# Split products in branch joining and output projection, a slot list by one-hot products, a weighted sum on TensorE, fewer operations per RWKV unit

**Trace summary.** The page is one execution under the profiler, slowest core; times in us unless marked ns, Lnnn a source line. Parts: engine busy times, 40 slices in busy tenths (PEclk is TensorE's granted clock), DMA queues, the critical chain, the costliest instruction groups (busy, mean ns, idle before and its releaser), DMA issues. The chain is left out here.

```text
span 2462.3 us, 56232 instructions
## 1 busy us (share of the span) xinstructions
PE 2069.9 (84%) x24073; PEld 1700.9 (69%) x24073; DVE 993.0 (40%) x2195; ACT 640.6 (26%) x1571; POOL 518.1 (21%) x638
## 2 busy tenths in 40 slices
PE   8899999888569963989989898899996399999940
PEld 8788888768446843989979797454454288788830
DVE  1566444246754425546546454421334000010036
ACT  2301112246445432334424232100111011111111
POOL 0000000008400027545746311111000300000012
PEclk9999999988878975999989899899997699999975
DMA  5233333214224242121111100333211499999944
GB/s 241 69 107 104 121 111 111 104 44 155 64 98 149 82 153 72 38 53 47 34 54 38 24 5 18 112 110 97 73 55 43 168 358 356 355 354 352 363 165 170
DMA packets 112789, 321.80 MB, mean 131 GB/s; under 512 B 19208, under 2 KB 65856, under 8 KB 101056
## 3 DMA queue, kind: packets, MB, share of 16 engines
q1 hardware_dynamic: 79392, 241.60, 27.7%
q0 software_dynamic: 11504, 42.00, 5.0%
q10 hardware_dynamic: 21680, 35.13, 4.2%
HBM read 252.26 MB, written 66.44 MB: 129 GB/s over the span
## 5 line engine op out<-in xcount | busy, mean ns | idle before, releaser
L2606 PEld LDWEIGHTS f_pab<-f_xt,f_w 128*128 128x128 f32 x2240 | 257.0, 193 | 17.4 <-issue 17.4
L2606 PE MATMUL f_pab<-f_xt,f_w 128*128 128x128 f32 x2240 | 257.3, 276 | 0.8 <-ACT f_xt L2636 0.8
L308 PE MATMUL b_ps<-b_h_hi,b_w_lo 128*128 128x512 f32 (+1 forms) x672 | 239.8, 357 | 8.3 <-DVE b_h_lo L382 8.3
L308 PE MATMUL b_ps<-b_h_lo,b_w_hi 128*128 128x512 f32 (+1 forms) x672 | 239.0, 356 | 0.0
L308 PE MATMUL b_ps<-b_h_hi,b_w_hi 128*128 128x512 f32 (+1 forms) x672 | 238.6, 355 | 0.0
L308 PEld LDWEIGHTS b_ps<-b_h_hi,b_w_lo 128*128 128x128 f32 x672 | 128.2, 191 | 26.1 <-issue 8.5
L308 PEld LDWEIGHTS b_ps<-b_h_hi,b_w_hi 128*128 128x128 f32 x672 | 128.1, 191 | 17.7
L308 PEld LDWEIGHTS b_ps<-b_h_lo,b_w_hi 128*128 128x128 f32 x672 | 128.2, 191 | 17.1
L2198 PE MATMUL e_pp<-y,e_wp 128*128 128x512 f32 (+1 forms) x384 | 137.7, 521 | 0.0
L1964 DVE TENSOR_TENSOR q_zz<-d_two_i,q_pn 128x128 f32<-128x128 f32 x400 | 100.1, 283 | 92.5 <-PE q_pn L1817 91.4
L2621 PE MATMUL f_po<-f_w,f_act 128*128 128x512 f32 x280 | 129.0, 603 | 3.8 <-issue 1.0
(11 more groups left out here) (458 smaller groups left out, 4365.0 us busy)
## 6 DMA issues: line engine op xcount, KB each, us to landing
f_w<-in_w SPq DMA_DIRECT2D x35, 2048.0 KB, 9.6
f_w<-in_w SPq DMA_DIRECT2D x35, 1024.0 KB, 9.8
ys_scratch<-f_out ACTq DMA_DIRECT2D x35, 512.0 KB, 9.0
b_wmod<-in_w_mod ACTq DMA_DIRECT2D x16, 1024.0 KB, 6.3
w_first<-in_w_in SPq DMA_DIRECT2D x14, 1024.0 KB, 4.8
sig_scratch<-b_stage POOLq DMA_DIRECT2D x20, 640.0 KB, 3.2
c_bc<-row_scratch SPq DMA_DIRECT2D x20, 512.0 KB, 3.7
su_scratch<-d_stage SPq DMA_DIRECT2D x16, 640.0 KB, 2.9
```

The source lines that it names most:

```text
L308: mm = pe.matmul(ps[j % 2][:, n, 0:width], rounded(wt[:, j // 2, k, (j % 2) * P:(j % 2 + 1) * P]), rounded(ht[:, k, first:first + width]), ...
L2606: mm = pe.matmul(pab[:, b, w, f * P:(f + 1) * P], w13[:, b, w, k, f * P:(f + 1) * P], xt[:, b, k], start=(k == 0), stop=(k == KD - 1))
```

**Starting point.**

- time, median of 3 runs: 2464.93 us
- the profiled execution's own time: 2463.85 us
- its span in the trace: 2462.3 us
- PE busy / DVE / ACT / POOL: 2069.9 / 993.0 / 640.6 / 518.1 us
- input projection, 83 to 484 us: PE busy 400.5 of 401.0 us, granted clock 0.99
- operands of the first pair of heads, about 900 to 963 us: (granted clock 0.66 over 900 to 1000 us)
- scan, 1000 to 1545 us: PE busy 488.7 of 545 us, granted clock 0.95
- joining, first items from 1571.9, start of its block 1553.4 us: PE busy 137.0 of 137 us over 1572 to 1709, clock 1.00
- output projection, about 1713 to 1889 us: PE busy 153.4 of 155 us over 1720 to 1875, clock 1.00
- routing and start of the experts, 1875 to 1953 us: PE busy 14.2 of 78 us, clock 0.51
- experts, 1953 to 2365 us: PE busy 408.2 of 412 us, clock 1.00, DMA share 0.93
- final sum, 2365 to 2462 us: DVE busy 60.5 of 97 us, DMA share 0.48

**Reference program.**

```python
def rwkv7_mix(xa, S0, p):
    ...
    for d in range(2):
        w = -jax.nn.softplus(-(p['rwkv_w0'][d] + jnp.tanh(xw @ p['rwkv_w1'][d]) @ p['rwkv_w2'][d])) - 0.5
        decay = jnp.exp(-jnp.exp(w)).reshape(hs)
        a = jax.nn.sigmoid(p['rwkv_a0'][d] + (xi @ p['rwkv_a1'][d]) @ p['rwkv_a2'][d])
        kd = (k * (1.0 + (a - 1.0) * p['rwkv_k_a'])).reshape(hs)
        y, S = rwkv7_scan(r, decay, kd, v, -kk, kk * a.reshape(hs), S0[:, d], reverse=(d == 1))
    ...
def hier_moe(h, p):
    ...
    top_p, top_i = lax.top_k(jax.nn.softmax(e_logits, axis=-1), EXPERT_TOP_K)      # 2 of 16 experts
    top_w = g_w * top_p / jnp.sum(top_p, axis=-1, keepdims=True)
    expert_id = g_sel[:, None] * EXPERTS_PER_GROUP + top_i
    ...
    act = jax.nn.silu(a) * b * combine[..., None]
    return jnp.einsum('nef,efd->nd', act, p['moe_w2'])

def trunk_layer(x, mod, s_rwkv, s_C, s_n, s_m, rows, p):
    shift1, scale1, gate1, shift2, scale2, gate2 = jnp.split(mod[:, None, :], 6, axis=-1)
    ...
    merged = jax.nn.sigmoid(ga) * (ya @ p['rwkv_w_proj']) + jax.nn.sigmoid(gb) * (yb @ p['mlstm_w_proj'])
    x = x + gate1 * (merged @ p['w_out'])
    h = rmsnorm(x, p['norm2_g']) * (1 + scale2) + shift2
    x = x + gate2 * hier_moe(h, p)
    return x, s_rwkv, s_C, s_n, s_m
# then one rmsnorm with final_norm_g over all tokens
```

**Change tried.** The joining and the output projection get split products of three fp32r parts as the input projection has them; ScalarE makes the high parts and VectorE the low ones, the output projection's weights arrive in sixteen slices through two buffers, and the modulation rows, which 16 products had spread over the partitions, are now written to DRAM once and read back by broadcasts. In the output projection the transposed tile has one buffer, and the router products of tile t - 2 stand ahead of the projection of tile t. The routing gets the slot list as 20 accumulated products of one-hot matrices. The final sum weighs and adds the two rows by products with diagonal matrices, VectorE keeps the gate and the residual, and each tile has its own gather buffer. Per RWKV unit, the shifted sum and its exponential are gone (the a side reads the exponential of the sum one column over, and ScalarE copies the edge column), and the first step of the keys moves from GpSimd to ScalarE; for the first pair of heads the b side moves from GpSimd to VectorE and two exponentials move to PSUM.

```diff
-    def shift(self, pool, k):
-
-        pool.wait_ge(self.cum_set, k + 1)
-        self.wait_sa(pool, k)
+    def key_part(self, act, k):
+
+        self.wait_sa(act, k)
         if k >= 2:
-            pool.wait_ge(self.a_set, k - 1)
-        pool.tensor_tensor(self.sx[:, k % 2], self.cum[:, k % 2], self.sa[:, k % 2, 0], ALU.subtract).then_inc(self.sx_set, 1)
-
-    def shifted_exp(self, act, k):
-        act.wait_ge(self.sx_set, k + 1)
-        act.activation(self.sx[:, k % 2], self.sx[:, k % 2], ACT.Exp, scale=-DECAY_C).then_inc(self.ex_set, 1)
+            act.wait_ge(self.k_set, k - 1)
+            act.wait_ge(self.kds_set, k // 2)
+        act.activation(self.kd[:, k % 2], self.sa[:, k % 2, 1], ACT.Identity, bias=self.c.one_less_ka[:, self.p:self.p + 1],
+                       scale=self.vec("rwkv_k_a")).then_inc(self.kd_part, 1)
+
+    def edge(self, act, k):
+
+        b, d = divmod(k, 2)
+        at = 0 if d == 0 else RC - 1
+        act.wait_ge(self.kn_set, b + 1)
+        act.activation(self.out(self.ar, k, 0)[:, :, at], self.chunked(self.kn[:, :])[:, :, at], ACT.Copy).then_inc(self.edge_set, 1)
 
     def keys(self, pool, k):
...
 
     def a_side(self, engine, k):
+        d = k % 2
+        to, of = (slice(1, RC), slice(0, RC - 1)) if d == 0 else (slice(0, RC - 1), slice(1, RC))
         engine.wait_ge(self.kn_set, k // 2 + 1)
-        engine.wait_ge(self.ex_set, k + 1)
-        engine.tensor_tensor(self.out(self.ar, k, 0), self.chunked(self.kn[:, :]), self.chunked(self.sx[:, k % 2]), ALU.mult).then_inc(self.a_set, 1)
+        engine.wait_ge(self.eneg_set, k + 1)
+        engine.tensor_tensor(self.out(self.ar, k, 0)[:, :, to], self.chunked(self.kn[:, :])[:, :, to],
+                             self.chunked(self.eneg[:, d])[:, :, of], ALU.mult).then_inc(self.a_set, 1)
 
     def b_side(self, engine, k):
...
@@ -1619,6 +1627,7 @@
                     u.ends(dve, k - 1)
                     u.r_side(dve, k - 1)
                     u.a_side(dve, k - 1)
+                    u.b_side(dve, k - 1)
                     u.k_side(dve, k - 1)
                     if k % 2 == 0:
                         u.bonus_source(dve, k // 2 - 1)
@@ -1629,17 +1638,16 @@
         @block.scalar
         def _(act):
             for k in range(UNITS):
+                u.key_part(act, k)
                 u.exps(act, k)
-                u.shifted_exp(act, k)
+                u.edge(act, k)
 
         @block.gpsimd
         def _(pool):
             for k in range(UNITS):
-                u.shift(pool, k)
                 u.keys(pool, k)
                 if k % 2 == 1:
                     u.key_sum(pool, k // 2)
-                u.b_side(pool, k)
 
         @block.tensor
         def _(pe):
...
-                        mm = pe.matmul(pp[:, n % 2, x, 0:width], wp[:, x, k, f * P:(f + 1) * P], c.y[:, 4 * x + k, first:first + width],
-                                       start=(k == 0), stop=(k == 3))
+                        for i, (wt, yt) in enumerate(((w_lo, y_hi), (w_hi, y_lo), (w_hi, y_hi))):
+                            mm = pe.matmul(pp[:, n % 2, x, 0:width], rounded(wt[:, f % 2, x, k]), rounded(yt[:, 4 * x + k, first:first + width]),
+                                           start=(k == 0 and i == 0), stop=(k == 3 and i == 2))
                 mm.then_inc(ready, 1)
 
         @block.vector
         def _(dve):
...
+            def w_rest(f):
+                dve.wait_ge(w_hi_set, f + 1)
+                dve.tensor_tensor(rounded(w_lo[:, f % 2]), w[:, f % 3], w_hi[:, f % 2], ALU.subtract).then_inc(w_split, 1)
+
+            def y_rest(m):
+                first, width = BLOCKS[m]
+                dve.wait_ge(y_hi_set, m + 1)
+                dve.tensor_tensor(rounded(y_lo[:, :, first:first + width]), c.y[:, :, first:first + width],
+                                  y_hi[:, :, first:first + width], ALU.subtract).then_inc(y_split, 1)
+            w_rest(0)
+            y_rest(0)
+            for r, (name, at) in enumerate(REPS):
+                for s in range(2):
+                    src = c.gain[:, 1, :, s] if at is None else c.mod[:, at:at + 8, s]
+                    dve.tensor_copy(cols_of[:, 8 * (2 * r + s):8 * (2 * r + s) + 8], src).then_inc(gathered, 1)
+            y_rest(1)
+            y_rest(2)
+            w_rest(1)
             for n, (f, m) in enumerate(items):
                 first, width = BLOCKS[m]
                 out = merged[:, f, first:first + width]
                 dve.wait_ge(ready, n + 1)
...
+            def w_high(f):
+                act.wait_ge(w_in[f % 3], 16 * (f // 3 + 1))
+                if f >= 2:
+                    act.wait_ge(ready, 3 * (f - 2) + 3)
+                act.activation(rounded(w_hi[:, f % 2]), w[:, f % 3], ACT.Copy).then_inc(w_hi_set, 1)
+
+            def y_high(m):
+                first, width = BLOCKS[m]
+                act.activation(rounded(y_hi[:, :, first:first + width]), c.y[:, :, first:first + width], ACT.Copy).then_inc(y_hi_set, 1)
+            y_high(0)
+            w_high(0)
+            y_high(1)
+            y_high(2)
+            act.wait_ge(rows_turned, 1)
+            act.activation(turned_rows, pr[0:64, 0:P], ACT.Copy).then_inc(rows_set, 1)
+            for f in range(1, KD):
+                w_high(f)
...
+            for n, (half, k) in enumerate(slices):
+                if n >= 2:
+                    sp.wait_ge(wo_split, n - 1)
+                sp.dma_start(wo[:, n % 2], io["w_out"][:, k, 512 * half:512 * half + 512]).then_inc(wo_in[n % 2], 16)
+                if n == 1:
+                    for s in range(2):
+                        for r in range(3):
+                            sp.dma_start(rep[:, r, s], c.mod_rows[2 * r + s].partition_broadcast(P)).then_inc(rep_in, 16)
+                if n == 3:
+                    load_x(0)
+                    sp.dma_start(wr[:, :, :], io["w_router"]).then_inc(r_in, 16)
+                    sp.dma_start(br, io["b_router"].partition_broadcast(P)).then_inc(r_in, 16)
+                    load_x(1)
+                    load_x(2)
             for t in range(TILES):
-                if t >= 2:
-                    sp.wait_ge(x2_set, 2 * t - 2)
-                sp.dma_start(x[:, t % 2], io["x"][t * P:(t + 1) * P, :]).then_inc(x_in[t % 2], 16)
-                if t >= 1:
-                    store(sp, t - 1)
-            store(sp, TILES - 1)
...
-                        mm = pe.matmul(po[:, n % 2], merged[:, k, t * P:(t + 1) * P], wo[half][:, k],
-                                       start=(k == 0), stop=(k == KD - 1))
+                        if t == 0:
+                            pe.wait_ge(wo_split, KD * half + k + 1)
+                        for i, (mt, wt) in enumerate(((m_lo, wo_hi), (m_hi, wo_lo), (m_hi, wo_hi))):
+                            mm = pe.matmul(po[:, n % 2], rounded(mt[:, t % 2, k]), rounded(wt[:, half, k]),
+                                           start=(k == 0 and i == 0), stop=(k == KD - 1 and i == 2))
                     mm.then_inc(projected, 1)
...
             for t in range(TILES + 2):
+                if t >= 2:
+                    logits(t - 2)
                 if t < TILES:
                     project(t)
                 if 1 <= t < TILES + 1:
                     turn(t - 1)
-                if t >= 2:
-                    logits(t - 2)
 
         @block.vector
         def _(dve):
...
+                if t + 2 < TILES:
+                    m_rest(t + 2)
                 dve.wait_ge(squared, t + 1)
                 dve.tensor_scalar(stat[:, 1, t:t + 1], stat[:, 0, t:t + 1], 1.0 / D, NORM_EPS, ALU.mult, ALU.add).then_inc(var_set, 1)
                 dve.wait_ge(std_set, t + 1)
                 own.did(dve.reciprocal(stat[:, 3, t:t + 1], stat[:, 2, t:t + 1]))
                 own.settle()
+                own.did(dve.scalar_tensor_tensor(xh[:, t % 3], x2, stat[:, 3, t:t + 1], rep[:, 2, s], ALU.mult, ALU.mult))
+                own.settle()
+                dve.tensor_tensor(xh[:, t % 3], xh[:, t % 3], rep[:, 1, s], ALU.add).then_inc(h2_set, 1)
                 if t >= 2:
-                    dve.wait_ge(h2_stored[t % 2], 16 * (t // 2))
-                    dve.wait_ge(turned, 2 * (t - 1))
-                own.did(dve.scalar_tensor_tensor(h2[:, t % 2], x2, stat[:, 3, t:t + 1],
-                                                 c.rep[:, 2, s], ALU.mult, ALU.mult))
-                own.settle()
-                dve.tensor_tensor(h2[:, t % 2], h2[:, t % 2], c.rep[:, 1, s], ALU.add).then_inc(h2_set, 1)
-                if t >= 2:
-                    logit(dve, t - 2)
+                    logit(t - 2)
             for t in range(TILES - 2, TILES):
-                logit(dve, t)
...
+            m_high(0)
+            for n in range(len(slices)):
+                wo_high(n)
+                if n == KD - 1:
+                    m_high(1)
             for t in range(TILES):
                 act.wait_ge(x2_set, 2 * t + 2)
                 if t >= 1:
```

(147 more changed lines are left out.)

188 lines of the change are left out of this document (101 added, 87 removed).

**Outcome.** Run time stayed within half a per cent, down by 0.29%.

The changed kernel takes 2458.51 us (median of 11 runs, 2451.68 to 2463.44), against 2464.93 us before. The ratio is 0.9971, with a 95% interval of 0.996 to 0.9983: faster by 0.3%, which is less than the 0.5% from which the forecast counts a kernel as faster. The profiled execution after has a span of 2456.7 us, 5.6 us less than before. That small number is the difference of two large ones, as the stages show: 97.8 us gained in four stages, 92.2 us lost in four others. Each boundary is the first instruction of the stage's block in the timeline.

The account below looks back on a forecast made before the run. It took TensorE to bound joining and output projection, a serial chain the routing, VectorE and gathers the final sum. Terms -26 + 65 - 22 - 30 - 4 gave -17 us; it predicted 2450 us, 2415 to 2486.

Parts of the forecast that it names:

- The gap in each tile: Output projection: TensorE waits about 5 us per tile for ScalarE's copies, the clock falls, about 22 us a tile instead of 16.4.
- that stage's term: Output projection: about 22 us a tile instead of 16.4, and 65 us more for the stage, fill included.
- the fill: Output projection: weights come through two buffers and share a queue with broadcasts, estimated at 45 us to fill.
- The joining: Joining of the branches: products fall from 137 to about 115 us, 10 us of splitting replaces 17 of spreading; 26 us off.
- The routing: Routing: 20 scatters with read-back are 31 us of chain, compares and products take about 9; 22 us off.
- The final sum: Final sum: VectorE sheds 20.3 us of weighing, and most of 27.3 us of gather waits goes; 30 us off.
- The RWKV units: Changes in the RWKV units: perhaps 4 us off.
- The way to be slower: Output projection: TensorE at half clock through most of each projection, 5 us more in eight tiles, 40 us; time 2488 us.

**Why the prediction named the parts and missed the sum.**

The forecast was 2450 us, 15 us faster, with a range of 2415 to 2486 us. The measured 2458.5 us lies inside the range, but the gain of 6.4 us is less than half of the forecast one. The main cause of the outcome is one stage: the output projection got 82.3 us longer (176.7 to 259.0 us) and gave back most of what joining, routing, final sum and the first operands had gained (34.7 + 19.1 + 30.1 + 13.9 = 97.8 us). In it the decisive part is where the router products stand. With them moved behind the projection again, and with the second buffer for the transposed tile that this order needs, the stage took 181.7 us and the kernel 2382.56 us, 3.4% below the kernel before.

- **The gap in each tile was forecast, and is what the runs show.** The prediction said that the router products now stand between the transposes and the next projection and need ScalarE's copies, which wait behind two splitting steps; about 5 us of gap and a lower clock, 22 us a tile. Measured were 5.8 us and 23.8 us a tile, against 16.4 before and 13.6 with the order put back. The difference of 10.2 us is made of the wait (5.8 us), the router products (3.6 us instead of 1.9) and about twelve products of the projection that start 0.43 us apart instead of 0.23 (2.4 us): 9.9 us.
- **The step that failed is the size of that stage's term.** The prediction added 65 us for it. Its 5.6 us more in a tile (22 against 16.4), taken for eight tiles, make 45 of them and leave 20 for the fill, the time until the weights are in and the first tile is out. The measured 82.3 us are 52 us from the first store of a normed tile to the tenth (194.8 us, 143.1 before) and 32 us from the start of the stage to the first store (55.9 us, 23.9 before), less 1 us behind them. In a tile the wait was 0.8 us longer than forecast and the products and the clock a little dearer, 23.8 us instead of 22. The larger miss is the fill: its length was near the estimate of 45 us (the first tile's products end 47.5 us in), but the old kernel had its first tile after 17.4 us, so that 20 us for the difference was too little. What the prediction left out is that the old kernel had loaded half of the projection's weights during the joining. This one term missed by 17 us; the joining gave 9 us more than forecast, and the small terms moved the sum by 3 us, so that a forecast gain of 17 us (written down as 15) became 5.6 us between the two traces.
- **It was not the split products.** With this stage back on f32 products, its weights loaded straight to their place and the new order kept, a tile took 23.7 us, the same, and the kernel 2449.88 us in one run. Split products shorten a projection by 3 us even in the slow order (13.5 against 16.4 us). The splitting steps took 2.1 us of that back by lengthening the wait from 3.7 to 5.8 us, and the router products, at the lower clock throughout, 0.9 us.
- **The fill.** The prediction named as its causes the two buffers for the weight slices and the queue shared with the broadcasts. The first store came 32 us later than before the change. With neither the two buffers nor any splitting it still came 17.8 us later (41.7 against 23.9 us), and TensorE waited 18.2 us for weights in that trace: the kernel before had issued the load of half of them at 1635.39 us, in the joining, and the change issues all of them inside the stage, with 3 MB of broadcasts. No run put that early load back, so this share is read from traces and not shown by a run of its own. With the broadcasts on another queue the kernel took 0.9969 of the time before the change, against 0.9971 with them where they were, and the first store came 1.5 us sooner: the order in the queue hardly matters. The page "DMA: Bandwidth & Descriptors" of the Trainium skill, section "Issuing engines are not separate DMA queues", says that DMAs started by different engines run on the same 16 DMA engines and interleave; the trace of that kernel agrees, as ScalarE's waits for the weights added up to 31.3 us instead of 32.8. The other 14.2 us of the fill go with the two buffers and the splitting together; that the buffers' round trips are what counts there is a reading of the timeline (twelve slices in 23.9 us), as more buffers alone weren't tried.
- **The joining** was forecast at -26 us and gave -34.7: the products took 112 us, not 115, and they began 9.6 us sooner in the stage, where the forecast had 7 (10 us of preparation for 17 of spreading rows). Its own two parts, 22 and 7 us, add up to 29, not to the 26 that it wrote, so 3 us of the miss are a slip of the sum.
- **The routing** was forecast at -22 us and gave -19.1: from the slot numbers to the list it took 12.7 us instead of 30.9, where the forecast had 9. **The final sum** came as forecast (-30, measured -30.1).
- **The RWKV units** were given 4 us. The operands of the first heads gained 13.9 us. There each of the ten units lost two serial GpSimd steps (0.88 and 0.83 us each) and a third moved to VectorE; no run tested this by itself. The scan's trace is 7.3 us longer, which the forecast did not have, so that its 4 us lie near the balance of 6.6 us by luck. Four traces of one and the same scan code lay between 593.2 and 600.0 us, against 589.9 in the only trace before. In each of them, and in the kernel with the first small step of each pass put back on GpSimd, TensorE waited 11.8 to 12.4 us for ScalarE's copies in the three passes that build operands, against 5.7 us before. So the small steps on ScalarE go with about 6 us more of waiting; how much of the 7.3 us that is stays open, and the kernel with the first step put back had the same time (0.9967 of the time before the change, against 0.9971).
- **The way to be slower** that the prediction named, 2488 us, was that TensorE stays at half clock through most of a projection. It does not: it came back 5.3 us into a projection of 13.5 us (1836.08 to 1841.35), 8.7 us after TensorE had started again with the router products. The page "TensorE: Matmul & The Clock Gate" of the Trainium skill, Part 1, says that the gate knows only the full and the half rate; this trace agrees, with products 0.43 and 0.23 us apart and nothing lasting between.

**What to carry to other kernels.**

When a step is moved ahead of the large work on an in-order engine to save a buffer, ask what it waits for: what was hidden behind one tile's products now stands open in every tile, and the clock falls on top. Here a second buffer for the transposed tile needed no memory at all, as the buffer of the weight slices was free by then, and the order that it allows was worth 76 us (2458.5 against 2382.6 us). When the way in which weights arrive is changed, look for what the old kernel loaded ahead of the stage. A change that gains in four stages and loses in a fifth looks like a change that does nothing; a table by stage shows it at once.

**What the runs showed that was not expected.**

The clock's share of a wait is large: of 10.2 us lost in a tile, 4.1 us came after the wait was over, at half clock. And the scan, whose code was the same in four of the profiled kernels, differed by 6.8 us between them (593.2 to 600.0 us), which is more than the whole gain of the change, while one wait inside it, TensorE's for ScalarE's copies, lay between 11.8 and 12.4 us in all of them. Here single traces could be compared in that wait, but not in the total.
